# Two-block transformer kernel: the first block's moving tiles move to one byte offset, the last down projection turns its operands round

## The chip, the cores and the metric

One core of a Trainium2 chip runs the whole kernel in one launch. The metric is the device time of that core in microseconds, the median of three runs. The engines are TensorE (PE: matmul, and its weight load, PEld), VectorE (DVE), ScalarE (ACT), GpSimd (POOL) and SyncE (SP), which issues the loads.

## What is computed

Two transformer blocks in float32 on 256 tokens of width 2048. The first has adaptive scales from a vector `c`, differential and indexed sparse attention, and a gated feed-forward part of width 5632. The second adds 16 meta tokens (272 positions), neighbourhood and latent attention, and a gated feed-forward part whose gate passes a convolution over positions. Cut to the lines that bear on the change:

```python
h = rms_norm(x, g_attn_pre) * (1.0 + scale_a) + shift_a
proj = h @ w_in                                     # 2048 -> 5456
...
mixed = jnp.concatenate([diff_out, dsa_out], -1) @ w_o
x = x + gate_a * rms_norm(mixed, g_attn_post)
h = rms_norm(x, g_ffn_pre) * (1.0 + scale_f) + shift_f
ff = (silu(h @ w_gate) * (h @ w_up)) @ w_down       # 2048 -> 5632 -> 2048
x = x + gate_f * rms_norm(ff, g_ffn_post)
# second block, with 16 meta tokens ahead of x
h = h + mix @ w_out
h = h + (silu(conv(n @ w_gate_2) + conv_b) * (n @ w_up_2)) @ w_down_2
return h[:, N_META:]
```

## The kernel before

Activations lie with features on partitions: a tile `x_res[:, t, 0:256]` holds 128 features of 256 tokens. Each float32 product is made of three fast matmuls (type fp32r): with w = w_hi + w_lo and x = x_hi + x_lo the kernel sums w_hi·x_hi, w_hi·x_lo and w_lo·x_hi (lines 2115, 2116, 2117 in `dense`).

Weights come in units of four 128-row slices by 512 columns (1 MB). SP loads a unit into one of four buffers `raw`, ACT writes its rounded copy `w_hi` (line 932, `split`), DVE the rest `w_lo` = raw − w_hi (line 1462, `rest`), and PE uses the unit: four output tiles m of 128 columns, for each the slices k of the unit, for each k the three matmuls, 48 in all. `w_hi` and `w_lo` have two buffers each, so ACT, DVE and PE work on neighbouring units. In `dense` a weight slice is the stationary operand, loaded anew for every matmul, and an activation tile of 256 columns (272 or 258 in parts of the second block) is the moving one. The orders of all engines are written out by hand, with semaphores between them.

The stages in the order of time: projection in (`in1`, 43 tiles of output, 16 slices k), attention, projection out (`out1`, 16 tiles), gate and up (`mlp1`, 88 tiles), `down1` (16 tiles, 44 slices k), then the second block: `in2`, attention, `out2`, `mlp2` and `down2`.

SBUF addresses are given out by a cursor that starts at byte 2208 of each partition. The buffers `raw`, `w_hi` and `w_lo` are 8192 bytes each, and a weight slice starts at a multiple of 512 in them, so every stationary weight slice starts at 160 modulo 256 (an exception is the last, 336 columns wide part of `in1`). Before the change the moving tiles start, counted from the weights and modulo 256:

- `x_hi[:, k, :]`: rows of 272 floats (1088 bytes), so 64·k; `x_lo[:, k, :]`, behind a gap of 64 bytes: 64·k + 64. This holds for `in1`, `out1`, `mlp1` and all of the second block that uses them.
- `hid_hi[:, k, :]`: 64 for every k (rows of 1024 bytes); `hid_lo[:, k, :]`: 128 for every k.

`down2` before is another form than `dense`: the stationary operand is a half (128 tokens) of a hidden tile, the moving one a weight slice of 512 columns, so the sum of a bank is 128 tokens by 512 features. It runs four blocks of 512 features, 12 units each, with two halves per unit (lines 2796, 2797, 2798). The residual is turned by 32 transposes on PE (`turn_residual`, line 2773) in units 2 to 9 of the first block and copied by ACT to `out_tok` (line 1426); at a block's end DVE adds the sums (line 2069) and ACT issues the two stores (`give`, line 1432). The end of the kernel is so: last matmul, DVE add, store.

Of the kernel before, what the change touches and what calls it, by code (L numbers as in the profile page):

```python
# [22 lines left out]
F32R = mybir.dt.float32r  # L23
# [4 lines left out]
P = 128  # L28
D = 2048
KT = D // P  # L30
S = 256
# [9 lines left out]
PROJ1 = 5456  # L41
PROJ2 = 3904
# [89 lines left out]
BLOCKS_OUT2 = BLOCKS_NA + 4  # L132

# [3 lines left out]
FREED_OUT2 = BLOCKS_OUT2 - 11  # L137
VEC_LOADS = sum(2 if n in ("mla_q_g_2", "mla_k_g_2") else 1 for p in PACKS[1:] for n, _, _ in p)
# [89 lines left out]
def program(nc, a):  # L228
    with ExitStack() as ctx:
# [34 lines left out]
        hid_lo = place("hid_lo", [P, FT, S], F32R)  # L264
# [139 lines left out]
        res_turned, res_copied = sem("residual_turned"), sem("residual_copied")  # L404
        y_added, y_out = sem("y_added"), [sem("y_out0"), sem("y_out1")]
# [36 lines left out]
        def one(rows=P):  # L442
# [11 lines left out]
             [(0, x_res[:, t, 0:S], gain[:, 0, t:t + 1], x_hi[:, t, 0:S], x_lo[:, t, 0:S],  # L454
               mod[:, SH_A + t:SH_A + t + 1]) for t in range(KT)], True, given=x_sum)
        norm("diff", S, P, [[dout[:, h, :]] for h in range(8)],
             [(h, dout[:, h, :], lamv[:, 7:8], x_hi[:, h, 0:S], x_lo[:, h, 0:S], None) for h in range(8)], True)
# [4 lines left out]
             [(0, x_res[:, t, 0:S], gain[:, 0, t:t + 1], x_hi[:, t, 0:S], x_lo[:, t, 0:S],  # L462
# [27 lines left out]
        ROW_TILES = 13  # L490

# [426 lines left out]
        def _(act):  # L918
# [245 lines left out]
            def take_out(g):  # L1164
                act.wait_ge(h_out, g + 1)
                b, h = out_bank(g), g % 8
                dst, src = {"diff": (dout[:, h, :], b[:, 0:S]), "dsa": (x_hi[:, 8 + h, 0:S], b[:, 0:S]),
                            "na": (na_out[:, h, 0:S], b[:, S:2 * S]),
                            "mla": (mla_out[:, h, 0:S], b[:, S:2 * S])}[kind(g)]
                act.activation(dst, src, ACT.Copy).then_inc(h_taken, 1)  # L1170
# [252 lines left out]
            def take_residual(q):  # L1423

                act.wait_ge(res_turned, q + 1)
                act.activation(out_tok[:, q, :], bank[4 + q % 4][:, :], ACT.Copy).then_inc(res_copied, 1)
# [8 lines left out]
            def down2(i):  # L1435

                for j in range(1, 13 if i < 3 else 12):
                    split(3 * COLS if 8 <= j < 12 else UK * COLS, used=j - 1, tiles=0 if j == 1 else None)
                    if i == 0 and 3 <= j < 11:
                        take_residual(j - 3)  # L1440
                    elif i and j in (2, 3):
                        give(2 * i + j - 4)
                su.at += 11
                t.at += 4
            for i in range(4):
                down2(i)
# [7 lines left out]
        def _(dve):  # L1454
# [326 lines left out]
            def take_low(g):  # L1781
# [4 lines left out]
                dve.tensor_tensor(x_lo[:, 8 + h, 0:S], out_bank(g)[:, 0:S], x_hi[:, 8 + h, 0:S],  # L1786
# [275 lines left out]
            def down2(i):  # L2062
                for j in range(1, 13 if i < 3 else 12):
# [7 lines left out]
            for i in range(4):  # L2071
                down2(i)
# [3 lines left out]
        def _(pe):  # L2076
# [11 lines left out]
            def dense(units, rows, hi, lo, n, cols=None, width=COLS, step=1, last_unit=True, base=0, ready=None,  # L2088
# [38 lines left out]
                else:  # L2127
                    t.at += 4

# [199 lines left out]
            for u in range(44):  # L2329
# [9 lines left out]
                dense([K16[part]], TAIL1 if in1_width(n) < COLS else FOUR, *xs(S), S, width=in1_width(n),  # L2339
# [230 lines left out]
            def out1(i, ready=None, bank_ready=None):  # L2570
                dense(K_O, FOUR, *xs(S), S, step=2, ready=ready, bank_ready=bank_ready)
# [24 lines left out]
            def mlp1(i, tile_ready=None, ada_block=None):  # L2596
                dense(K16, FOUR, *xs(S), S, tile_ready=tile_ready,
# [4 lines left out]
                dense(K16, FOUR, *xs(S), S, base=4, bank7=None if ada_block is None else ada_block + 1)  # L2602
# [164 lines left out]
            def turn_residual(q):  # L2767

                g, half = divmod(q, 2)
                if q >= 4:  # L2770
                    pe.wait_ge(res_copied, q - 3)
                for m in range(4):
                    ins = pe.transpose(bank[4 + q % 4][:, P * m:P * m + P], x_res[:, 4 * g + m, P * half:P * half + P],
                                       ident)
                ins.then_inc(res_turned, 1)

            def down2(i):

                low_ready = hidden_ready(FT)
                for j, (k0, nk) in enumerate(K44):  # L2780
                    ps = d.at % SPLIT
                    if i == 0:
                        low_ready(j)
                        if 2 <= j < 10:
                            turn_residual(j - 2)
                    pe.wait_ge(raw_free[ur.at % RAW], ur.rounds())
                    wh, wl_ = (w[ps][:, 0:nk * COLS].rearrange("p (k c) -> p k c", k=nk) for w in (w_hi, w_lo))
                    for half in range(2):
                        if j == 0 and i < 2:
                            pe.wait_ge(bank_freed, 4 + 4 * (FREED_OUT2 + 11))  # L2790
                        elif j == 0:
                            pe.wait_ge(y_added, 2 * (i - 2) + half + 1)
                        out = bank[2 * (i % 2) + half][:, :]
# [5 lines left out]
                        if j == 11:  # L2799
                            ins.then_inc(tile_done, 2)  # L2800
                    if j < 11:
                        ins.then_inc(split_used, 1)
                    d.at += 1
                    ur.at += 1
                t.at += 4
            pe.wait_ge(up_freed, 4 + 4 * 22)
            for i in range(4):
                down2(i)
# [24 lines left out]
```

## Time and profile before

| | |
|---|---|
| median of three runs | 2579.07 us (2578.61 to 2580.59) |
| profiled execution, its own time | 2583.03 us |
| its span, first to last instruction | 2581.2 us |
| PE busy | 2475.4 us (96%), 18966 matmuls |
| DVE, ACT, POOL busy | 1439.2, 1032.2, 292.0 us |
| mean granted clock of TensorE | 0.979 of full speed |
| read from HBM | 498.04 MB, 194 GB/s over the span |

The page gives busy time per engine; a matmul's recorded time (some 0.28 us) is longer than the distance to the next one's start, since matmuls overlap in the array. What a stream of matmuls costs is therefore read from starts, or from the number of matmuls in a stretch of time.

### The profile page before, as it was taken

The numbers are of one execution on the slowest core, as the hardware profiler recorded it, in microseconds if no ns is written. First come the engines' busy times: TensorE is split into PE (matmuls) and PEld (weight loads), VectorE is DVE, ScalarE is ACT, GpSimd is POOL, SyncE is SP. The second block draws the span as 40 slices with busy tenths as digits, with TensorE's granted clock in tenths as the row PEclk, the third lists the DMA queues.
The fourth block names the chain that finished last, engine by engine and source line by source line (L and its number), as shares of the span: only waits on it lengthen the run. The fifth ranks groups of instructions, "written<-read, shape, count | busy, mean of one in ns | idle before, by whom it ended". The sixth has DMA issues, their size and how long they took to land.

```text
span 2581.2 us, 45664 instructions
## 1 busy us (share of the span) xinstructions
PE 2475.4 (96%) x18966; PEld 2296.1 (89%) x18966; DVE 1439.2 (56%) x1918; ACT 1032.2 (40%) x1332; POOL 292.0 (11%) x372
## 2 busy tenths in 40 slices
PE   6999988989999999999989998999999999999999
PEld 4999847979999999999979997778899999998877
DVE  3687657966674444444455555655655555554443
ACT  3533244344434343333334335443444444443332
POOL 5000122410100000011113002103000000000000
PEclk8999989989999999999989999999999999999999
DMA  9887864977786555555554451324455555554553
GB/s 353 290 288 268 286 211 168 337 271 237 249 294 200 184 185 189 178 185 186 179 146 149 139 160 54 126 71 131 132 188 185 179 179 179 180 185 169 193 202 131
DMA packets 263858, 504.18 MB, mean 195 GB/s; under 512 B 17152, under 2 KB 26283, under 8 KB 263467
## 3 DMA queue, kind: packets, MB, share of 16 engines
q1 hardware_dynamic: 257899, 494.97, 57.3%
q10 hardware_dynamic: 5840, 7.52, 0.9%
q8 instruction: 87, 1.43, 0.2%
q14 instruction: 32, 0.26, 0.0%
HBM read 498.04 MB, written 2.10 MB: 194 GB/s over the span
## 4 chain that ended last, share of the span: by engine, by line
PE 78%; DVE 8%; ACT 4%; issue 4%; DMA 3%; SPq 1%; ACTq 1%; POOL 1%; DVEq 0%; POOLq 0%
PE bank L2115 21%; PE bank L2117 20%; PE bank L2116 20%; ACT w_hi L932 3%; DVE w_lo L1462 3%; PE bank L2798 3%; PE bank L2796 3%; PE bank L2797 3%; PE bank L2150 1%; DMA raw<-in_w_in 1%; DVE ada_acc L1490 1%; DVE tmp L1596 1%; SPq L643 1%; PE bank L2259 1%; DMA staged<-in_w_ada 1%
## 5 line engine op out<-in xcount | busy, mean ns | idle before, releaser
L1462 DVE TENSOR_TENSOR w_lo<-raw,w_hi 128x2048 fp32r<-128x2048 f32 (+3 forms) x386 | 862.7, 2235 | 937.6 <-ACT w_hi L932 937.3
L2115 PE MATMUL bank<-x_hi,w_hi 128*128 128x256 f32 (+2 forms) x4608 | 1316.6, 286 | 37.1 <-DVE w_lo L1462 20.3
L2117 PE MATMUL bank<-x_hi,w_lo 128*128 128x256 f32 (+2 forms) x4608 | 1306.4, 283 | 0.0
L2116 PE MATMUL bank<-x_lo,w_hi 128*128 128x256 f32 (+2 forms) x4608 | 1300.7, 282 | 0.0
L932 ACT ACTIVATE w_hi<-raw 128x2048 fp32r<-128x2048 f32 (+3 forms) x386 | 718.7, 1862 | 1027.7 <-PE bank L2117 745.3
L2115 PEld LDWEIGHTS bank<-x_hi,w_hi 128*128 128x128 f32 x4608 | 872.2, 189 | 74.7 <-issue 41.3
L2116 PEld LDWEIGHTS bank<-x_lo,w_hi 128*128 128x128 f32 x4608 | 872.0, 189 | 1.2 <-issue 1.2
L2117 PEld LDWEIGHTS bank<-x_hi,w_lo 128*128 128x128 f32 x4608 | 871.8, 189 | 0.0
L2117 PE MATMUL bank<-hid_hi,w_lo 128*128 128x256 f32 x704 | 198.5, 282 | 0.0
L2115 PE MATMUL bank<-hid_hi,w_hi 128*128 128x256 f32 x704 | 196.8, 280 | 0.9 <-DVE w_lo L1462 0.9
L2116 PE MATMUL bank<-hid_lo,w_hi 128*128 128x256 f32 x704 | 197.1, 280 | 0.0
L797 POOL TENSOR_TENSOR hid_lo<-gpad,hid_hi 128x256 f32 x88 | 61.0, 726 | 996.4 <-ACT hid_hi L1417 503.2
L2796 PE MATMUL bank<-w_hi,hid_hi 128*128 128x512 f32 x352 | 138.4, 393 | 2.1 <-DVE gpad L2057 1.4
L2798 PE MATMUL bank<-w_lo,hid_hi 128*128 128x512 f32 x352 | 140.0, 398 | 0.0
L2797 PE MATMUL bank<-w_hi,hid_lo 128*128 128x512 f32 x352 | 138.0, 392 | 0.0
L2115 PEld LDWEIGHTS bank<-hid_hi,w_hi 128*128 128x128 f32 x704 | 133.7, 190 | 1.5 <-issue 1.5
L2116 PEld LDWEIGHTS bank<-hid_lo,w_hi 128*128 128x128 f32 x704 | 132.2, 188 | 0.0
L2117 PEld LDWEIGHTS bank<-hid_hi,w_lo 128*128 128x128 f32 x704 | 131.7, 187 | 0.0
L1490 DVE SCALAR_TENSOR_TENSOR ada_acc<-raw,csilu,ada_acc 128x512 f32<-128x512 f32 x120 | 97.2, 810 | 3.8 <-DMA raw<-in_w_ada 0.4
L2796 PEld LDWEIGHTS bank<-w_hi,hid_hi 128*128 128x128 f32 x352 | 66.2, 188 | 17.7 <-DVE w_lo L1462 2.0
L2797 PEld LDWEIGHTS bank<-w_hi,hid_lo 128*128 128x128 f32 x352 | 66.2, 188 | 16.2
L2798 PEld LDWEIGHTS bank<-w_lo,hid_hi 128*128 128x128 f32 x352 | 66.1, 188 | 14.3
(337 smaller groups left out, 1662.0 us busy)
## 6 DMA issues: line engine op xcount, KB each, us to landing
raw<-in_w_gate SPq DMA_DIRECT2D x88, 1024.0 KB, 5.2
raw<-in_w_up SPq DMA_DIRECT2D x88, 1024.0 KB, 5.2
raw<-in_w_ada SPq DMA_DIRECT2D x72, 1024.0 KB, 6.5
raw<-in_w_in SPq DMA_DIRECT2D x68, 1024.0 KB, 5.5
raw<-in_w_down SPq DMA_DIRECT2D x64, 1024.0 KB, 5.0
raw<-in_w_down SPq DMA_DIRECT2D x32, 768.0 KB, 4.3
beside<-in_w_ada SPq DMA_DIRECT2D x16, 1024.0 KB, 7.7
raw<-in_w_o SPq DMA_DIRECT2D x16, 1024.0 KB, 6.5
```

Of the source, the lines that this page charges most:

```text
L643: sp.dma_start(staged[4 * s + q][:, :].rearrange("p (k c) -> p k c", k=nk), src).then_inc(staged_in[4 * s + q], 16)
L797: pool.tensor_tensor(lo, gpad[:, m, 0:S], hi, ALU.subtract).then_inc(hid_low, 1)
L932: act.activation(w_hi[ps][:, 0:width], raw[slot][:, 0:width], ACT.Copy).then_inc(hi_ready, 1)
L1462: dve.tensor_tensor(w_lo[ps][:, 0:width], raw[slot][:, 0:width], w_hi[ps][:, 0:width], ALU.subtract).then_inc(raw_free[slot], 1)
L1490: ins = dve.scalar_tensor_tensor(ada_acc[:, :], w, s, ada_acc[:, :], ALU.mult, ALU.add)
L1596: dve.scalar_tensor_tensor(dst, src, gcol, spread_row(name, g, rows, n["n"]), ALU.mult, ALU.mult).then_inc(n_app, 1)
L2115: pe.matmul(out, wh[:, k, c], hi(k0 + k), start=a0, stop=False)
L2116: pe.matmul(out, wh[:, k, c], lo(k0 + k), start=False, stop=False)
L2117: ins = pe.matmul(out, wl_[:, k, c], hi(k0 + k), start=False, stop=z)
L2796: pe.matmul(out, hi, wh[:, k, :], start=j == 0 and k == 0, stop=False)
L2797: pe.matmul(out, lo, wh[:, k, :], start=False, stop=False)
L2798: ins = pe.matmul(out, hi, wl_[:, k, :], start=False, stop=j == 11 and k == nk - 1)
```

## The change

The cursor moves on 64 bytes ahead of `x_res` and no longer ahead of `x_lo`. New names `x1_hi` and `x1_lo` (`TURN` is 128), with rows of 256 floats, lie in the room of `x_hi` and `x_lo`, 128 bytes behind their start, and the first block uses these. `hid_hi` and `hid_lo` both start 128 bytes behind a base at 224, at 96 modulo 256. So `x1_hi`, `x1_lo`, `hid_hi` and `hid_lo` all start 192 bytes behind the weights modulo 256, for every k. In the second block `x_hi[:, k, :]` and `x_lo[:, k, :]` both start 64·k + 64 behind them.

`down2` becomes `dense`, as `down1` is: weights stationary, hidden tiles of 256 tokens moving, features on partitions. DVE adds each finished tile to `x_res` (`onto_residual`), PE transposes the sum (24 of 32 transposes in units 3 to 8 of the last block, 8 behind the last matmul), ACT copies a bank of 512 to `out_tok` and issues the store.

```diff
-        x_res = place("x_res", [P, KT, N2])
+        cursor[0] += 64
+        x_res = place("x_res", [P, KT, N2])
         x_hi_at = cursor[0]
         x_hi = place("x_hi", [P, KT, N2], F32R)
-        cursor[0] += 64
         x_lo_at = cursor[0]
         x_lo = place("x_lo", [P, KT, N2], F32R)
+        x1_hi = place("x1_hi", [P, KT, S], F32R, at=x_hi_at + TURN)
+        x1_lo = place("x1_lo", [P, KT, S], F32R, at=x_lo_at + TURN)
         arena = cursor[0]
-        hid_hi = place("hid_hi", [P, FT, S], F32R)
-        cursor[0] += 64
-        hid_lo = place("hid_lo", [P, FT, S], F32R)
+        hid_hi, hid_lo = (place(f"hid_{part}", [P, FT, S], F32R, at=arena + TURN + 4 * FT * S * i)
+                          for i, part in enumerate(("hi", "lo")))
+        cursor[0] += TURN + 8 * FT * S
...
@@ ACT
             def give(q):
-                act.wait_ge(y_added, q + 1)
-                g, half = divmod(q, 2)
+                half, g = Y_ORDER[q]
+                act.wait_ge(y_turned, q + 1)
+                act.activation(out_tok[:, q, :], bank[4 + q % 2][:, :], ACT.Copy).then_inc(y_copied, 1)
+                act.wait_ge(y_copied, q + 1)
                 act.dma_start(a["out"][0, P * half:P * half + P, COLS * g:COLS * g + COLS],
                               out_tok[:, q, :]).then_inc(y_out[q % 2], 16)
...
@@ DVE, down2
-                for half in range(2):
-                    q = 2 * i + half
-                    dve.wait_ge(res_copied, q + 1)
-                    dve.wait_ge(tile_done, 4 + 4 * (BLOCKS_OUT2 + 22) + 4 * i + 2 * half + 2)
-                    dve.tensor_tensor(out_tok[:, q, :], out_tok[:, q, :], bank[2 * (i % 2) + half][:, :],
-                                      ALU.add).then_inc(y_added, 1)
+                for m in range(4):
+                    onto_residual(i, m, 4 * (BLOCKS_OUT2 + 22), S)
...
@@ PE
+            xs1 = (lambda k: x1_hi[:, k, :]), (lambda k: x1_lo[:, k, :])
...
-                dense(K16, FOUR, *xs(S), S, tile_ready=tile_ready,
+                dense(K16, FOUR, *xs1, S, tile_ready=tile_ready,
...
-                    for half in range(2):
...
-                        for k in range(nk):
-                            hi, lo = (x[:, k0 + k, P * half:P * half + P] for x in (hid_hi, hid_lo))
-                            pe.matmul(out, hi, wh[:, k, :], start=j == 0 and k == 0, stop=False)
-                            pe.matmul(out, lo, wh[:, k, :], start=False, stop=False)
-                            ins = pe.matmul(out, hi, wl_[:, k, :], start=False, stop=j == 11 and k == nk - 1)
...
+            down(0, ready=hidden_ready(FT))
+            loop(2, (12, 4, 12), lambda i: down(i + 1))
+            def turn_out(j):
+                q = j - Y_FIRST
+                if not 0 <= q < 6:
+                    return
+                half, g = Y_ORDER[q]
+                pe.wait_ge(bank_freed, 4 + 4 * (FREED_ALL - 1))
+                if q >= 2:
+                    pe.wait_ge(y_copied, q - 1)
+                for m in range(4):
+                    ins = pe.transpose(bank[4 + q % 2][:, P * m:P * m + P], x_res[:, 4 * g + m, P * half:P * half + P],
+                                       ident)
+                ins.then_inc(y_turned, 1)
+            down(3, ready=turn_out)
+            pe.wait_ge(y_copied, 6)
+            for m in range(4):
+                pe.wait_ge(bank_freed, 4 + 4 * (FREED_ALL - 1) + m + 1)
+                for half in range(2):
+                    ins = pe.transpose(bank[4 + half][:, P * m:P * m + P], x_res[:, 12 + m, P * half:P * half + P], ident)
+                    if m == 3:
+                        ins.then_inc(y_turned, 1)
```

What the engines issue moves at these places. On PE at a transpose of the residual in `down2`, before (`cst` is the identity, `bank` the sum, `w_hi_54` the second buffer of `w_hi`):

```order
L2796 MATMUL bank<-w_hi_54,hid_hi 128x512
L2797 MATMUL bank<-w_hi_54,hid_lo 128x512
L2798 MATMUL bank<-w_lo_56,hid_hi 128x512
L2773 MATMUL bank<-cst,x_res 128x128 [waits hidden_low]
L2773 MATMUL bank<-cst,x_res 128x128 x3
L2796 MATMUL bank<-w_hi_53,hid_hi 128x512 [waits raw_free0]
```

and now, at the end of the program on PE:

```order
L2113 MATMUL bank<-hid_hi,w_hi_54 128x256
L2114 MATMUL bank<-hid_lo,w_hi_54 128x256
L2115 MATMUL bank<-hid_hi,w_lo_56 128x256
L2788 MATMUL bank<-cst,x_res 128x128 [waits bank_freed,y_copied]
L2788 MATMUL bank<-cst,x_res 128x128
L2788 MATMUL bank<-cst,x_res 128x128 [waits bank_freed]
```

Matmuls of 512 columns became twice as many of 256, and eight transposes, each pair behind a tile's add, now follow the last of them. On ACT at the end, before:

```order
L932 ACTIVATE w_hi_54<-raw_50 128x1536 [waits split_used,raw_loaded1]
L1432 DMA out_x<-out_tok 128x512 [waits y_added] x2
L229 UNCONDITIONAL_BRANCH [waits y_out1,y_out0]
```

and now:

```order
L938 ACTIVATE w_hi_54<-raw_50 128x1536 [waits split_used,raw_loaded1]
L1438 ACTIVATE out_tok<-bank 128x512 [waits y_turned]
L1440 DMA out_x<-out_tok 128x512 [waits y_copied]
L1438 ACTIVATE out_tok<-bank 128x512 [waits y_turned]
L1440 DMA out_x<-out_tok 128x512 [waits y_copied]
L232 UNCONDITIONAL_BRANCH [waits y_out1,y_out0]
```

A copy stands ahead of each of the last two stores, and the second copy stands behind the first store on ACT's queue.

## Rows read from the trace of the kernel before

**Rows 1.** Page, parts 1 and 2: PE's busy time, and granted clock by slices.
```profile
PE 2475.4 (96%) x18966; PEld 2296.1 (89%) x18966; DVE 1439.2 (56%) x1918; ACT 1032.2 (40%) x1332; POOL 292.0 (11%) x372
PEclk8999989989999999999989999999999999999999
```
**Rows 2.** Page, part 4: the chain that ended last, by engine and by line.
```profile
PE 78%; DVE 8%; ACT 4%; issue 4%; DMA 3%; SPq 1%; ACTq 1%; POOL 1%; DVEq 0%; POOLq 0%
PE bank L2115 21%; PE bank L2117 20%; PE bank L2116 20%; ACT w_hi L932 3%; DVE w_lo L1462 3%; PE bank L2798 3%; PE bank L2796 3%; PE bank L2797 3%; PE bank L2150 1%; DMA raw<-in_w_in 1%; DVE ada_acc L1490 1%; DVE tmp L1596 1%; SPq L643 1%; PE bank L2259 1%; DMA staged<-in_w_ada 1%
```
**Rows 3.** Stretches: in1, mlp1, down1, mlp2, down2; busy us (count), clock, DMA.
```profile
core 0: us, PE busy (x) PEld busy (x) DVE busy (x) ACT busy (x) POOL busy (x), PEclk, DMA share, GB/s
47.00:320.00 273.00, 268.29 (x2221) 251.49 (x2220) 198.72 (x268) 104.39 (x116) 22.87 (x20) 0.99 0.83 288
...
725.00:1066.00 341.00, 339.77 (x2897) 338.73 (x2896) 160.41 (x105) 135.56 (x120) 19.07 (x28) 1.00 0.61 201
1066.00:1328.00 262.00, 256.50 (x2172) 255.24 (x2171) 109.22 (x76) 94.81 (x78) 31.34 (x32) 0.99 0.51 167
...
1850.00:2327.00 477.00, 472.96 (x3958) 470.77 (x3957) 261.23 (x292) 201.43 (x246) 26.34 (x40) 1.00 0.56 181
2327.00:2578.20 251.20, 248.80 (x1089) 201.26 (x1088) 105.12 (x60) 88.83 (x60) 2.62 (x4) 1.00 0.51 175
```
**Rows 4.** PE alone in stretches within mlp1, down1, mlp2 and down2.
```profile
880.00:1040.00 160.00, 160.00 (x1366) 1.00 0.58 184
1100.00:1320.00 220.00, 219.66 (x1869) 1.00 0.50 170
1940.00:2080.00 140.00, 138.74 (x1163) 1.00 0.56 181
2404.50:2450.00 45.50, 45.50 (x198) 1.00 0.54 189
```
**Rows 5.** Timeline of PE in in1: start us, recorded us, line, operands.
```profile
97.67 0.28 PE L2115 MATMUL bank<-x_hi,w_hi 128*128 128x256 f32 x1
97.79 0.28 PE L2116 MATMUL bank<-x_lo,w_hi 128*128 128x256 f32 x1
97.90 0.28 PE L2117 MATMUL bank<-x_hi,w_lo 128*128 128x256 f32 x1
98.02 0.28 PE L2115 MATMUL bank<-x_hi,w_hi 128*128 128x256 f32 x1
...
98.72 0.28 PE L2115 MATMUL bank<-x_hi,w_hi 128*128 128x256 f32 x1
98.83 0.28 PE L2116 MATMUL bank<-x_lo,w_hi 128*128 128x256 f32 x1
98.95 0.28 PE L2117 MATMUL bank<-x_hi,w_lo 128*128 128x256 f32 x1
99.07 0.28 PE L2115 MATMUL bank<-x_hi,w_hi 128*128 128x256 f32 x1
```
**Rows 6.** Page, part 5: DVE's and ACT's work on a unit of weights.
```profile
L1462 DVE TENSOR_TENSOR w_lo<-raw,w_hi 128x2048 fp32r<-128x2048 f32 (+3 forms) x386 | 862.7, 2235 | 937.6 <-ACT w_hi L932 937.3
L932 ACT ACTIVATE w_hi<-raw 128x2048 fp32r<-128x2048 f32 (+3 forms) x386 | 718.7, 1862 | 1027.7 <-PE bank L2117 745.3
```
**Rows 7.** Waits of PE: who for whom, us in total, times, longest.
```profile
PE bank L2115 <- DVE w_lo L1462: 21.2, 27, 3.4
```
**Rows 8.** Timeline of the end: start us, recorded us, engine, line.
```profile
2577.48 0.40 PE L2798 MATMUL bank<-w_lo,hid_hi 128*128 128x512 f32 x1
2577.99 0.69 DVE L2069 TENSOR_TENSOR out_tok<-out_tok,bank 128x512 f32<-128x512 f32 x1 [1.39 <-PE bank L2798]
2578.70 0.34 ACTq L1432 DMA_DIRECT2D out_x<-out_tok  x1
```
**Rows 9.** Lines 1426, 2010 and 2773 each by itself: recorded ns min/median/max.
```profile
L1426 ACT ACTIVATE out_tok<-bank x8: 575/577/578, 2341.8 to 2381.9; 128x512 f32<-128x512 f32 x8
L2010 DVE TENSOR_TENSOR x_res<-x_res,bank x32: 406/417/427, 1657.3 to 1803.1; 128x258 f32<-128x258 f32 x32
L2773 PE MATMUL bank<-cst,x_res x32: 270/272/273, 2339.7 to 2380.6; 128*128 128x128 f32 x32
```

More of the change, by code:

```diff
@@ L41 @@
 PROJ1 = 5456
+TURN = 128
 PROJ2 = 3904
@@ L453, in program @@
         norm("attn_pre", S, D, [[x_res[:, t, 0:S] for t in range(KT)]],
-             [(0, x_res[:, t, 0:S], gain[:, 0, t:t + 1], x_hi[:, t, 0:S], x_lo[:, t, 0:S],
+             [(0, x_res[:, t, 0:S], gain[:, 0, t:t + 1], x1_hi[:, t, :], x1_lo[:, t, :],
                mod[:, SH_A + t:SH_A + t + 1]) for t in range(KT)], True, given=x_sum)
         norm("diff", S, P, [[dout[:, h, :]] for h in range(8)],
-             [(h, dout[:, h, :], lamv[:, 7:8], x_hi[:, h, 0:S], x_lo[:, h, 0:S], None) for h in range(8)], True)
+             [(h, dout[:, h, :], lamv[:, 7:8], x1_hi[:, h, :], x1_lo[:, h, :], None) for h in range(8)], True)
         norm("attn_post", S, D, [[branch_a[:, t, :] for t in range(KT)]],
@@ L461, in program @@
         norm("ffn_pre", S, D, [[x_res[:, t, 0:S] for t in range(KT)]],
-             [(0, x_res[:, t, 0:S], gain[:, 0, t:t + 1], x_hi[:, t, 0:S], x_lo[:, t, 0:S],
+             [(0, x_res[:, t, 0:S], gain[:, 0, t:t + 1], x1_hi[:, t, :], x1_lo[:, t, :],
                mod[:, SH_F + t:SH_F + t + 1]) for t in range(KT)], True, column=True)
@@ L1421, in _, with down2 @@
             loop(10, (8, 8, 0, 8, 4), lambda i: mlp2(i + 1))
-            def take_residual(q):
-                act.wait_ge(res_turned, q + 1)
-                act.activation(out_tok[:, q, :], bank[4 + q % 4][:, :], ACT.Copy).then_inc(res_copied, 1)
+            def down2(i):
+                split_block(12)
+                t.at += 4
+            loop(3, (12, 4, 0, 12, 12), down2)
             def give(q):
-                act.wait_ge(y_added, q + 1)
-                g, half = divmod(q, 2)
+                half, g = Y_ORDER[q]
+                act.wait_ge(y_turned, q + 1)
+                act.activation(out_tok[:, q, :], bank[4 + q % 2][:, :], ACT.Copy).then_inc(y_copied, 1)
+                act.wait_ge(y_copied, q + 1)
                 act.dma_start(a["out"][0, P * half:P * half + P, COLS * g:COLS * g + COLS],
                               out_tok[:, q, :]).then_inc(y_out[q % 2], 16)
[L1435 to L1446, printed above, removed]
+            for j in range(1, 12):
+                split(3 * COLS if j >= 8 else UK * COLS, used=j - 1, tiles=0 if j == 1 else None)
+                if Y_FIRST + 1 <= j < Y_FIRST + 7:
+                    give(j - Y_FIRST - 1)
             give(6)
@@ L1785, in take_low @@
                 dve.wait_ge(h_taken, g + 1)
-                dve.tensor_tensor(x_lo[:, 8 + h, 0:S], out_bank(g)[:, 0:S], x_hi[:, 8 + h, 0:S],
+                dve.tensor_tensor(x1_lo[:, 8 + h, :], out_bank(g)[:, 0:S], x1_hi[:, 8 + h, :],
                                   ALU.subtract).then_inc(h_low, 1)
@@ L2062, in down2 @@
             def down2(i):
-                for j in range(1, 13 if i < 3 else 12):
+                for j in range(1, 13):
                     rest(3 * COLS if 8 <= j < 12 else UK * COLS)
-                for half in range(2):
-                    q = 2 * i + half
-                    dve.wait_ge(res_copied, q + 1)
-                    dve.wait_ge(tile_done, 4 + 4 * (BLOCKS_OUT2 + 22) + 4 * i + 2 * half + 2)
-                    dve.tensor_tensor(out_tok[:, q, :], out_tok[:, q, :], bank[2 * (i % 2) + half][:, :],
-                                      ALU.add).then_inc(y_added, 1)
-            for i in range(4):
-                down2(i)
+                for m in range(4):
+                    onto_residual(i, m, 4 * (BLOCKS_OUT2 + 22), S)
+            loop(3, (12, 12, 0), down2)
+            for j in range(1, 12):
+                rest(3 * COLS if j >= 8 else UK * COLS)
+            for m in range(4):
+                onto_residual(3, m, 4 * (BLOCKS_OUT2 + 22), S)
         @block.tensor
@@ L2338, in _ @@
                 ur.at = in1_unit(part, n)
-                dense([K16[part]], TAIL1 if in1_width(n) < COLS else FOUR, *xs(S), S, width=in1_width(n),
+                dense([K16[part]], TAIL1 if in1_width(n) < COLS else FOUR, *xs1, S, width=in1_width(n),
                       banks=lambda m: in1_bank(u, m), lag=IN1_BANKS,
@@ L2570, in out1 @@
             def out1(i, ready=None, bank_ready=None):
-                dense(K_O, FOUR, *xs(S), S, step=2, ready=ready, bank_ready=bank_ready)
+                dense(K_O, FOUR, *xs1, S, step=2, ready=ready, bank_ready=bank_ready)
                 ada_sum(i + ADA_OUT1)
```

42 lines of the change are left out of this document (7 added, 35 removed).

## The prediction

> **What bounds the kernel now.** I read the page first, then the chain, then the time in stretches, then starts of single matmuls. PE is busy in 96% of the span [rows 1] and 78% of the chain that ended last is PE's, most of it on the three matmul lines of `dense` [rows 2]. By stretches it is clearer: in `mlp1` PE is busy for 339.77 of 341 us, in `down1` for 256.50 of 262, in `mlp2` for 472.96 of 477, in `down2` for 248.80 of 251.20 [rows 3]. DVE and ACT are busy about half of that, and DMA 0.83 in `in1`, 0.5 to 0.6 elsewhere. PE waits for the low half of the weights 21.2 us in all, in 27 places [rows 7], which are the first units of a stage. So the kernel is paced by the distance from one matmul's start to the next one's, and this distance is what the change turns on.
>
> That distance I take from counts. `mlp1`: 160 us hold 1366 matmuls, 117.1 ns each. `down1`: 220 us hold 1869, 117.7 ns. `down2` with its 512 columns: 45.5 us hold 198, one of which only reaches in, so 231.0 ns [rows 4]. The clock is granted in full there (1.00, the level of 2.4 GHz), at which 256 columns take 106.7 ns and 512 take 213.3. There are so 10 to 11 ns over the columns at 256 and 18 ns at 512, and they are what an operand's place could give back.
>
> **A pattern in these numbers.** Twelve matmuls of `in1`, one round of the four offsets that k gives, take 99.07 − 97.67 = 1.40 us, 116.7 ns each, with single distances of 0.11 and 0.12 us [rows 5]. Sixteen columns of four bytes are 64 bytes and take 6.67 ns at that clock. In these steps the distances are 17.5 (116.7 ns, `in1`), 17.66 (117.7, `down1`) and, for 512 columns, 34.65 (231.0); the columns alone are 16 and 32. The steps of 64 bytes are also those by which the tiles' offsets differ. I read this so: a start falls on a step that the addresses of the tile that streams and of the slice that loads decide, and the present layouts, whose offset changes between hi and lo or with k, mix distances near 17 and near 18. A layout with one offset for all tiles repeats after one matmul, so it would settle at 17 steps, 113.3 ns, or at 18, 120.0 ns. No row shows which of them offset 192 gives: before, it occurs for single tiles only. The bounds from rows are 106.7 ns (columns alone) below and 120 ns (the 0.12 of a single distance) above. I take 17 steps: it is nearest to the 0.11 that the present layouts also reach, and the least over the 16 that any streaming needs.
>
> **The change part by part.**
>
> *First block, moving tiles at 192.* `in1` has 43 tiles × 16 k × 3 = 2064 matmuls, of which 144 on the narrow part stay without one offset; `out1` 768, `mlp1` 4224. So 6912 matmuls × (117.1 − 113.3) ns = −26.3 us. `down1`: 2112 × (117.7 − 113.3) = −9.3 us. Can the others follow? A unit of 48 then takes 5.44 us on PE. ACT's 1.86 and DVE's 2.24 us on it [rows 6] are 4.1 in a row, and with two buffers they have a whole unit's time each. If that cover went, each unit would wait for DVE, and rows 7 would grow from 21.2 us. DMA at 0.83 would need 3% more in `in1`: still under 0.9. I cost both at nothing.
>
> *Second block, offsets of x_hi and x_lo.* Both now start at 64·k + 64, where x_hi was at 64·k. Here are some 6800 matmuls (1488 of `in2`, 288 of the latent projections, 768 of `out2`, 4224 of `mlp2`). 140 us of `mlp2` hold 1163, 120.4 ns with 256 and 258 columns mixed [rows 4]. All four offsets still occur, in other pairs. The gain or loss is a third of a step either way, 2.2 ns × 6800 = ±15 us. I take zero.
>
> *`down2` turned round.* Removed: 4 × 44 × 2 × 3 = 1056 matmuls × 231.0 ns = 244.0 us. Added: 4 × 4 × 44 × 3 = 2112 × 113.3 = 239.4 us. That is −4.7 us; the even point is 115.5 ns per matmul. 32 transposes stay, 24 of them in the stream as before; a change of bank between blocks goes the way of `down1`, which shows no gap that matters. The eight that leave the stream cost some 0.1 us each: −0.7 us. DVE's eight adds of 0.69 become 16 of about 0.42 [rows 8, 9], off the path except at the end. Behind DVE's four adds at a block's end stands `rest` of the next unit but one, which PE wants only 5 us later.
>
> *The end.* Before: the last matmul starts at 2577.48 and the span ends at 2581.2, 3.7 us: matmul 0.5, add 0.69, store 2.5 [rows 8]. Now: matmul 0.4, add 0.42, a pair of transposes 0.37, copy 0.58, issue 0.34, second copy 0.58 and its hand-over 0.1, store 2.5 [rows 8, 9], in all 5.3 us: +1.6 us. Six of the eight last transposes run beside DVE's last add.
>
> *Sum.* −26.3 − 9.3 − 4.7 − 0.7 + 1.6 = −39.4 us. From the profiled execution's own 2583.03 us that is 2543.6; this execution lies 4.0 us above the median of the runs, so against the median 2579.07 − 39.4 = 2539.7 us. I say 2540.
>
> **A rule that speaks against it.** PE's weight load and its matmul overlap throughout: in `mlp1` PEld is busy for 338.73 of 341 us [rows 3], and yet the distance is 117.1 ns and not 106.7. The Trainium skill, in "TensorE: Matmul & The Clock Gate", section "Step-by-step: what each phase is for", says that TensorE has two independent SBUF read ports, one for the moving operand and one for the weight load, so that loading the next weights takes nothing from the running matmul. By that rule the byte offset should not matter at all, and the first block keeps its time; it is the first rival below. The same page, section "Back-to-back issue gap", gives N/2.4 + 2.5 ns, 109.2 ns at 256 and 215.8 ns at 512 columns, by which turning `down2` would cost an estimated 1056 × (2 × 109.2 − 215.8) = +2.7 us; the trace has 117 and 231 ns in their place, so it does not hold for this stream.
>
> **The rivals.**
>
> *Offsets do nothing* (chance 0.17). The distance stays at 116.7 to 117.7. For it: three stretches with different offsets differ by only 1 ns [rows 4, 5]. Against: they do differ, steadily, and between stages with the same shape. First block 0, `down2` 2112 × 117.7 − 244.0 = +4.6, the rest +0.9: 2584.6; at 116.7 ns everywhere −2.8 − 2.1 + 2.5 + 0.9 = −1.5: 2577.6. That the addresses do not come out as meant is the same case.
>
> *Between the two* (0.17). A repeat of three matmuls (hi, lo, and w_lo's) at 52 steps, 115.6 ns each: −10.4 − 4.4 + 0.1 + 0.9 = −13.8 us, 2565.
>
> *18 steps, slower* (0.20). One offset fixes the bad case rather than the good one: every start meets what now only some meet. For it: single distances of 0.12 us are more frequent than those of 0.11 in rows 5. 6912 × 2.9 = +20.0, `down1` 2112 × 2.3 = +4.9, `down2` 253.4 − 244.0 = +9.4, the rest +0.9: +35 us, 2614. It decides from 117.4 ns on: below that the sum of first block and `down1` is a gain.
>
> *The second block pays* (0.04 as a case of its own). Its new pairs cost 15 us while the first block gains as forecast: 2555.
>
> **How the numbers follow.** 17 steps in the first block has 0.42. A measurement of this kernel can tell about 0.2%, 5.2 us, from no change. Faster by more than that: 0.42 + 0.17 + 0.04, and a little of "nothing": 0.64. Within it: 0.15. Slower: 0.21. The range starts at the forecast with the second block gaining its 15 us, 2525, and ends behind the case "offsets do nothing", at 2590; it leaves out the case of 18 steps, which has 0.2.
>
> **What would show it.** In the trace after, 160 us of `mlp1` should hold 1412 matmuls and 220 us of `down1` 1941 where each step is right; at 18 steps 1333 and 1833. `down2` should last 242 us, with distances as in `down1`. `in2` and `mlp2` should keep their counts within 2%. The last matmul of 256 columns should start 5.3 us ahead of the end. The forecast is wrong if the distance in `down1`, whose tiles all have one offset, stays above 115.5 ns: then `down2` loses, too. It is wrong in another way if PE's waits for `w_lo` grow by what the matmuls give back.

## The result, and the profile after

The change runs in 2566.47 us (2557.05 to 2570.09, 5 runs) against 2580.59 us before (2578.61 to 2582.36, 5 runs): ratio 0.9938, interval 0.9925 to 0.9951, so 16 us less by the ratio, with 3 us of doubt, and 14 us less by the medians. Measured twice more, beside other runs of before, it came to 0.994 (0.9923 to 0.9957) and 0.9936 (0.9918 to 0.9954). The forecast was −39.4 us, to 2540 us: the kernel did become faster and its time is in the range, but the sum overstated the gain by some 23 us. The numbers of the profile below are from one execution, which took 2557.05 us, the shortest of them all; it flatters the change by some 9 us.

The page after, part 1, beside [rows 1]:

```profile
PE 2447.0 (96%) x20022; PEld 2320.8 (91%) x20022; DVE 1438.6 (56%) x1926; ACT 1034.2 (40%) x1332; POOL 290.1 (11%) x372
```

1056 matmuls more, and PE busy for 28 us less. PE alone by stretches, after; the columns are the stretch, its length, busy us (matmuls), granted clock, DMA share and GB/s. The stretches are one in `mlp1`'s first part, one in its second, the four blocks of `down1`, one in `mlp2` and two in `down2`:

```profile
626.00:650.00 24.00, 24.00 (x206) 1.00 0.60 200
840.00:1040.00 200.00, 199.74 (x1755) 1.00 0.60 192
1060.00:1110.00 50.00, 50.00 (x443) 1.00 0.57 189
1120.00:1170.00 50.00, 50.00 (x443) 1.00 0.55 188
1175.00:1235.00 60.00, 60.00 (x512) 1.00 0.56 191
1240.00:1290.00 50.00, 50.00 (x443) 1.00 0.44 147
1920.00:2060.00 140.00, 138.83 (x1163) 1.00 0.56 180
2310.00:2360.00 50.00, 49.95 (x441) 1.00 0.56 189
2370.00:2420.00 50.00, 50.00 (x443) 1.00 0.54 184
```

A stretch counts two matmuls that only reach into it. So 50 us with 443 are 113.4 ns a matmul: this is the forecast of 17 steps, to a tenth. But the third block of `down1`, with the same code, the same tiles and the same clock, has 510 in 60 us, 117.7 ns, and so has 626 to 650 in `mlp1`. In [rows 4] `down1` had 117.7 everywhere. Where every tile is at 192, a stream (the matmuls between two pauses of PE) settles on one of two distances, a short and a long one, and on nothing between. From here on, "beat" means the mean distance that a stream holds. The change from one beat to the other comes where PE has paused, or where a stream runs on into these tiles from others, as behind the narrow part of `in1`. Timeline at the end of that third block (start us, recorded us, engine, line, operands):

```profile
1234.94 0.28 PE L2115 MATMUL bank<-hid_hi,w_lo 128*128 128x256 f32 x1
1235.06 0.28 PE L2113 MATMUL bank<-hid_hi,w_hi 128*128 128x256 f32 x1
1235.17 0.28 PE L2114 MATMUL bank<-hid_lo,w_hi 128*128 128x256 f32 x1
1235.29 0.28 PE L2115 MATMUL bank<-hid_hi,w_lo 128*128 128x256 f32 x1
1235.74 0.38 PE L2113 MATMUL bank<-hid_hi,w_hi 128*128 128x256 f32 x1 [0.17 <-DVE w_lo L1461]
1235.96 0.28 PE L2114 MATMUL bank<-hid_lo,w_hi 128*128 128x256 f32 x1
...
1236.42 0.28 PE L2115 MATMUL bank<-hid_hi,w_lo 128*128 128x256 f32 x1
1236.53 0.28 PE L2113 MATMUL bank<-hid_hi,w_hi 128*128 128x256 f32 x1
1236.64 0.28 PE L2114 MATMUL bank<-hid_lo,w_hi 128*128 128x256 f32 x1
1236.76 0.28 PE L2115 MATMUL bank<-hid_hi,w_lo 128*128 128x256 f32 x1
```

Three matmuls take 0.35 us ahead of the pause, 0.34 behind it. Held for a block of 528 matmuls, the difference, 4.4 ns a matmul, is 2.3 us.

The end after, beside [rows 8]:

```profile
2549.98 0.28 PE L2115 MATMUL bank<-hid_hi,w_lo 128*128 128x256 f32 x1
2550.00 0.97 PEld L2788 LDWEIGHTS bank<-cst,x_res 128*128 128x128 f32 x8
2550.09 1.12 PE L2788 MATMUL bank<-cst,x_res 128*128 128x128 f32 x8
2550.29 0.42 DVE L2009 TENSOR_TENSOR x_res<-x_res,bank 128x256 f32<-128x256 f32 x1 [0.60 <-PE bank L2115]
2551.14 0.60 ACT L1438 ACTIVATE out_tok<-bank 128x512 f32<-128x512 f32 x1 [7.46 <-PE bank L2788]
2551.76 0.34 ACTq L1440 DMA_DIRECT2D out_x<-out_tok  x1
2552.15 0.60 ACT L1438 ACTIVATE out_tok<-bank 128x512 f32<-128x512 f32 x1 [0.41 <-ACT out_tok L1438]
2552.78 0.34 ACTq L1440 DMA_DIRECT2D out_x<-out_tok  x1
```

From the last matmul's start to the end of the span, 2555.3, are 5.3 us: add, transposes, copy, issue, second copy, issue and store, one behind the other.

Where the time went, from the starts of the first and last matmul of each part in four traces (us):

| part | before | after | after, second trace | after, third trace | forecast of the difference |
|---|---|---|---|---|---|
| to the first matmul on `w_hi` | 43.2 | 41.9 | 46.6 | 46.8 | 0 |
| from there to `down1` | 1024.4 | 1008.7 | 1011.5 | 1011.8 | −26.3 |
| `down1` | 251.6 | 245.0 | 245.0 | 247.1 | −9.3 |
| from its end to `down2` | 1009.3 | 1008.1 | 1009.7 | 1007.6 | 0 |
| `down2` | 249.0 | 246.3 | 246.3 | 250.4 | −5.4 |
| end | 3.7 | 5.3 | 5.3 | 5.3 | +1.6 |
| span | 2581.2 | 2555.3 | 2564.3 | 2569.0 | −39.4 |

The second trace (E4 below) is 9 us longer than the first, and more than half of that, 4.7 us, comes ahead of the first matmul on `w_hi`, where PE waits for the first loads, `w_ada` among them: nothing that the change touches. The third (E11) also loses 4.1 us in `down2`, whose first and third block ran at the long distance there; its lines stand at E2.

### The profile page after: what moved, and what is told of

It reads as the page before. It is cut to its first block, busy times and chain, and to the rows that moved or that the text cites. A ratio compares the mean times of both kernels' runs of the same rounds, so it can differ in the third digit from the quotient of the medians.

```text
span 2555.3 us, 47889 instructions
## 1 busy us (share of the span) xinstructions
PE 2447.0 (96%) x20022; PEld 2320.8 (91%) x20022; DVE 1438.6 (56%) x1926; ACT 1034.2 (40%) x1332; POOL 290.1 (11%) x372
## 4 chain that ended last, share of the span: by engine, by line
PE 77%; DVE 9%; ACT 5%; issue 4%; DMA 3%; SPq 1%; POOL 1%; DVEq 0%; ACTq 0%; POOLq 0%
PE bank L2113 24%; PE bank L2114 23%; PE bank L2115 23%; ACT w_hi L938 4%; DVE w_lo L1461 3%; DMA raw<-in_w_in 2%; PE bank L2150 1%; DVE ada_acc L1489 1%; DVE tmp L1595 1%; SPq L649 1%; PE bank L2259 1%; SPq L742 1%; ACT x_hi L1049 0%; PE bank L2460 0%; POOL diag L866 0%
## 5 line engine op out<-in xcount | busy, mean ns | idle before, releaser
L2113 PE MATMUL bank<-hid_hi,w_hi 128*128 128x256 f32 x1408 | 391.1, 278 | 3.9 <-DVE w_lo L1461 2.0
L2114 PE MATMUL bank<-hid_lo,w_hi 128*128 128x256 f32 x1408 | 389.8, 277 | 0.0
L2115 PE MATMUL bank<-hid_hi,w_lo 128*128 128x256 f32 x1408 | 389.8, 277 | 0.0
L2113 PEld LDWEIGHTS bank<-hid_hi,w_hi 128*128 128x128 f32 x1408 | 265.3, 188 | 5.2 <-issue 2.8
L2114 PEld LDWEIGHTS bank<-hid_lo,w_hi 128*128 128x128 f32 x1408 | 264.4, 188 | 0.0
L2115 PEld LDWEIGHTS bank<-hid_hi,w_lo 128*128 128x128 f32 x1408 | 264.3, 188 | 0.0
L1663 DVE TENSOR_TENSOR proj<-proj,bank 128x256 f32<-128x256 f32 (+1 forms) x129 | 46.8, 415 | 8.0 <-PE bank L2115 7.6
L1049 ACT ACTIVATE x_hi<-tmp 128x258 fp32r<-128x258 f32 (+2 forms) x56 | 23.3, 423 | 67.5 <-DVE tmp L1595 67.5
L1629 DVE SCALAR_TENSOR_TENSOR acc_beside<-beside,csilu,acc_beside 128x512 f32<-128x512 f32 x60 | 46.6, 777 | 3.3 <-DMA beside<-in_w_ada 2.1
L2150 PE MATMUL bank<-raw,csilu 128*32 128x512 f32 x320 | 44.5, 633 | 3.0 <-DMA raw<-in_w_ada 2.3
L1419 ACT ACTIVATE gpad<-tmp 128x256 f32<-128x256 f32 x44 | 17.8, 404 | 37.7 <-DVE tmp L2050 37.7
```

Of the source, the lines that this page charges most:

```text
L1629: ins = dve.scalar_tensor_tensor(acc_beside[:, :], w, c_, acc_beside[:, :], ALU.mult, ALU.add)
L1663: dve.tensor_tensor(t_, t_, in1_bank(u, m)[0:rows, 0:S], ALU.add).then_inc(bank_freed, 2 if tail and m == 2 else 1)
L2113: pe.matmul(out, wh[:, k, c], hi(k0 + k), start=a0, stop=False)
L2114: pe.matmul(out, wh[:, k, c], lo(k0 + k), start=False, stop=False)
L2115: ins = pe.matmul(out, wl_[:, k, c], hi(k0 + k), start=False, stop=z)
L2150: ins = pe.matmul(ada_bank(s)[32 * k:32 * k + 32, :], csilu[:, 4 * q + k:4 * q + k + 1].broadcast_to([P, 32]), w[:, k * COLS:(k + 1) * COL ...
```

## The experiments

Each is told by its edit, what was expected and what it gave. "Before" was measured anew beside each group; its medians were 2583.72, 2584.55 and 2585.49 us.

**E1: `down2` turned round, offsets as before.**

```diff
-        cursor[0] += 64
         x_res = place("x_res", [P, KT, N2])
...
+        cursor[0] += 64
         x_lo_at = cursor[0]
...
-        x1_hi = place("x1_hi", [P, KT, S], F32R, at=x_hi_at + TURN)
-        x1_lo = place("x1_lo", [P, KT, S], F32R, at=x_lo_at + TURN)
+        x1_hi, x1_lo = x_hi[:, :, 0:S], x_lo[:, :, 0:S]
...
+        hid_hi = place("hid_hi", [P, FT, S], F32R)
+        cursor[0] += 64
+        hid_lo = place("hid_lo", [P, FT, S], F32R)
```

> Only down2 is turned round; all tiles stand where they stood before (x_hi at 64k, x_lo at 64k+64, hid_hi at 64, hid_lo at 128 behind the weights). Theory (the offset sets the distance between matmuls): down2 runs like down1 did with these offsets, 117.8 ns per matmul without exception, so 2112 x 117.8 = 248.8 us against 244.1, and with 1.6 us more at the end and about 2 us more at block boundaries the kernel is slower than before by 5 to 8 us. Rival (turning the operands round is itself the gain and the offset does nothing): the distance in down2 is below 115.5 ns and the kernel is faster than before by 3 us or more.

Measured: 2588.3 us, ratio 1.0012 (1.0001 to 1.0023): +3 us by the ratio, +4.6 by the medians, a little under the 5 to 8 expected. In the trace `down2` took 254.2 us against 249.0, plus 1.6 at the end: +6.8, as the theory has it. `down2` in this run, 2405 to 2445 us:

```profile
2405.00:2445.00 40.00, 40.00 (x342) 1.00 0.48 162
```

Two off for those that reach in, that is 117.6 ns. Over all of `down2` the mean distance without pauses was 117.8 ns. With the old offsets, turning the operands round costs.

**E2: the offsets, `down2` in its old form.** The code of before, with the layout and the `x1` names of the change.

> All offsets as in the change, down2 in its old form with 512 moving columns. Theory: the first block keeps its whole gain, 7056 + 2112 matmuls at a mean near 115 instead of 117.2 ns, about -20 us in the trace; down2 stays at 229 to 233 ns a matmul, since there the weights move and the slice that loads sits at 192 - a new place whose effect no run shows yet. The kernel is faster than before by 8 to 22 us. Rival (the gain needs down2 turned round): within 3 us of before.

Measured: 2565.7 us, ratio 0.9945 (0.9923 to 0.9966); the change in the same group 0.994. So the offsets alone give the whole gain, as far as the times can tell. The distances in `down2` with 512 moving columns:

```profile
2340.00:2530.00 190.00, 189.19 (x835) 1.00 0.57 195
```

Without pauses they average 229.0 ns, 2.1 less than before (231.1): the old form gains from the new offset too, where it is the slice that loads whose place has moved. It took 246.9 us and 3.7 at the end, together 250.6; the turned form in the first two traces of the change 246.3 and 5.3, together 251.6. But the turned form can also catch the long beat, and the old form did not in either of its traces at 192 (E2 and E10, 246.9 us both). In the third trace of the change (E11) two of four blocks were long:

```profile
2320.00:2370.00 50.00, 50.00 (x427) 1.00 0.54 178
2445.00:2495.00 50.00, 50.00 (x427) 1.00 0.51 173
```

Two off, these are 117.6 ns. Over the six traces with the turned form at 192, `down2` took 245.9 to 250.4 us, so with its end it lies 0.6 to 5.1 us above the old form. The times of whole runs (here, and E9 against E10) do not tell the two forms apart.

**E3: the second block's offsets as before.** `x_hi` at 64·k and `x_lo` at 64·k + 64, the first block's tiles at 192.

```diff
-        cursor[0] += 64
         x_res = place("x_res", [P, KT, N2])
...
+        cursor[0] += 64
         x_lo_at = cursor[0]
...
-        x1_hi = place("x1_hi", [P, KT, S], F32R, at=x_hi_at + TURN)
+        x1_hi = place("x1_hi", [P, KT, S], F32R, at=x_hi_at + TURN + 64)
```

> The change, but with x_hi of the second block again at 64k and x_lo at 64k+64 behind the weights; the first block's tiles stay at 192. In the trace of the change the second block's 256-column matmuls of mlp2 went from 117.76 to 118.23 ns, the 272-column ones of in2 from 125.16 to about 125.9, and those of 258 columns from 120.05 to 119.79. Theory: these three return to their old values, +1.2, -1.0 and -0.8 us, so the second block's offsets are worth less than 2 us and the time stays within 2 us of the change. Rival (the second block's new pairs ate a part of the gain): 5 to 15 us faster than the change.

Measured: 2562.98 us, ratio 0.9921 (0.9904 to 0.9938), 4.5 us under the change's 2567.51, but the intervals overlap. In the trace the means went back as expected: 117.76 ns at 256 columns of `mlp2` (118.23 in the change), 125.12 at 272 (125.92), 120.0 at 258 (119.8). Over 2112, some 1700 and 2880 matmuls that is −1.0, −1.3 and +0.7 us. So by the distances the second block's new pairs cost about 2 us, not the 15 of my bound. The time fell between the theory (within 2 us) and the rival (5 to 15 us faster); with intervals that overlap, it decides nothing.

**E4: the change a second time.**

> The change itself, profiled a second time. In its first trace stretches between two pauses of PE ran wholly at 113.3 ns or wholly at 117.8 ns. Theory (a beat is caught when the stream starts anew and then held until the next pause, and which one it is depends on the length of the pause): the same two distances appear and nothing between them, but other stretches have the longer one, so that the share of the longer beat differs and accounts for the difference in span between the two traces to within 2 us. Rival (the beat belongs to a place in the program): the same stretches have the same beat, and the spans differ for another reason.

Measured: 2567.51 us, ratio 0.994 (0.9923 to 0.9957). The same two distances and nothing between, but the theory's second half fell: `down1` is the same to 0.1 us, with its third block long again, and the spans differ mostly elsewhere (table above). The blocks of `down1`, first, second and third, in this run:

```profile
1067.00:1117.00 50.00, 50.00 (x444) 1.00 0.56 190
1125.00:1175.00 50.00, 50.00 (x444) 1.00 0.55 183
1184.00:1240.00 56.00, 56.00 (x478) 1.00 0.52 177
```

In a third trace (E11) the first block was long as well:

```profile
1067.00:1117.00 50.00, 50.00 (x427) 1.00 0.55 187
1125.00:1175.00 50.00, 50.00 (x444) 1.00 0.52 180
1184.00:1240.00 56.00, 56.00 (x478) 1.00 0.53 181
```

So neither the place in the program nor chance alone sets it: some streams come out the same every time, others do not. Nor does the length of the pause ahead: in E2 PE stood for the same 0.61 us between starts ahead of the third block of `down1` as in the three traces of the change, and there the third block was short and the fourth long.

**E5, E6, E7: all tiles of the first block and of both down projections at another single offset.** One number: `TURN` is 192, 0 and 64 for the offsets 0, 64 and 128.

```diff
-TURN = 128
+TURN = 192
```

> The change with one number altered: all moving tiles of the first block and of both down projections at 0 modulo 256 behind the weights, hi and lo alike, in place of 192. Theory A (one offset for all tiles is what matters, whichever it is): 113.3 ns and 117.8 ns beats as at 192, time within 5 us of the change. Theory B (192 is the good one): a longer distance. Before, the distances behind matmuls whose tile stood at 0 averaged 118.1 ns, so 9168 + 2112 matmuls x (118.1 - 114.6) = 39 us slower than the change.

> As the run before, with the tiles at 64. Theory A: within 5 us of the change. Theory B: behind tiles at 64 the distances averaged 117.4 to 119.1 ns before (the one pair of equal offsets in a row, 64 to 64 in down1, had 120.0), so 11280 x 3 to 5.4 ns = 34 to 61 us slower than the change.

> As before, with the tiles at 128. Theory A: within 5 us of the change. Theory B by single distances before: behind tiles at 128 they averaged 115.1 to 115.3 ns, the lowest of the four offsets and below the 116.7 of 192, so by them 128 would be as good as 192 or better: between 5 us faster and 8 us slower than the change.

Measured, with the mean distance of the regular matmuls in `down1` (2112 of them) from each trace:

| offset | time, us | ratio to before | distance, ns |
|---|---|---|---|
| 0 | 2611.76 | 1.0098 (1.0069 to 1.0128) | 120.0 |
| 64 | 2591.11 | 1.002 (1.0005 to 1.0035) | 117.8 |
| 128 | 2602.38 | 1.0068 (1.0045 to 1.0091) | 118.7 |
| 192 (E4) | 2567.51 | 0.994 (0.9923 to 0.9957) | 114.5 |

The same 160 us of `mlp1`, 880 to 1040, in the runs with 0, 64 and 128:

```profile
880.00:1040.00 160.00, 160.00 (x1336) 1.00 0.57 182
```
```profile
880.00:1040.00 160.00, 160.00 (x1357) 1.00 0.58 184
```
```profile
880.00:1040.00 160.00, 160.00 (x1348) 1.00 0.57 184
```

Two off for those that reach in, these are 119.9, 118.1 and 118.9 ns. At 0 nearly every distance of `down1` is 120.0 ns, eighteen steps; at 64 the beat is the 117.8 of before throughout, though made otherwise: single distances are 117 to 119 ns, where before they went 120, 118, 115. At 128 it is a round of five, 115 to 122 ns. Theory A fell: it is not one offset for all that helps, it is 192, of the four tried. Theory B's price was near for 0 (44 us over the change, 39 expected) and too high for 64 (24, against 34 to 61). And my reading of single distances, by which 128 should have been best, fell too.

These runs move the moving tiles and leave the weights, so by themselves they do not show that it is the one address against the other that counts. The narrow part of `in1` bears on that: there the tiles stand where they stand everywhere, but the weight slices start at another place for each k. In the run with offset 0 its matmuls of 128 weight columns averaged 117.8 ns, against 120.0 elsewhere; in the change 118.4, against 113.3. So the weights' address has its part.

**E8: an identity transpose ahead of a stream.**

```diff
                             if bank7 is not None and m == 3:
                                 pe.wait_ge(ada_copied, bank7)
+                            if m == 0 and begin:
+                                pe.transpose((banks(m) if banks else bank[base + m])[:, 0:P], ident, ident)
```

> The change, with one 128x128 transpose of the identity ahead of a stream's first matmul, into the bank that this matmul then overwrites: behind every group of one-column matmuls (the sums for the scales) in in1, out1 and mlp1, and at the start of every gate block and every down block, 43 transposes in all. In both traces of the change the beat after a group of one-column matmuls was the long one every time (117.8 ns, held for 46 to 238 matmuls), and after transposes or 512-column matmuls the short one. Theory (what stands directly ahead of a stream sets its beat): all these streams run at 113.3 ns; some 2900 matmuls x 4.4 ns = -13 us, less 43 x 0.2 = 9 us for the transposes and the new starts: 2 to 8 us faster than the change, and a share of short distances over 0.9 in the first block. Rival (the beat is set by the length of the pause alone): the long beat stays in half of the streams and the kernel is 5 to 10 us slower than the change.

Measured: 2560.56 us, ratio 0.9907 (0.9878 to 0.9937). `begin` is set for the streams that the expectation lists. In `mlp1`, the four streams behind a group of one-column matmuls, in the first trace of the change:

```profile
624.00:649.00 25.00, 25.00 (x215) 1.00 0.65 220
671.00:696.00 25.00, 25.00 (x214) 1.00 0.62 213
718.00:743.00 25.00, 25.00 (x214) 1.00 0.62 211
766.00:791.00 25.00, 25.00 (x215) 1.00 0.60 202
```

and with the transpose between:

```profile
624.00:643.00 19.00, 19.00 (x170) 1.00 0.69 233
671.00:689.00 18.00, 18.00 (x161) 1.00 0.67 224
718.00:736.00 18.00, 18.00 (x161) 1.00 0.65 218
764.00:783.00 19.00, 19.00 (x163) 1.00 0.66 218
```

All four were long (some 213 in 25 us); with it three of four are short (168 in 19, 159 in 18 us) and the last is long (161 in 19). These four alone prove little: without the transpose, three of them were long in E4 and only one in E11. The expectation's "every time" was one stream too many. At the starts of blocks the transpose did nothing: two of the four `down1` blocks were long, and `down1` took 247.3 us, 2.3 more than in the change. The share of distances under 115.5 ns in the first block rose to 0.74 from 0.65, not to over 0.9. Half of the theory stands. Counted over all traces with the first block at 192: of the streams directly behind sums into `ada_acc` columns, 11 in each trace, 46 of 55 were long without the transpose (E2, E3, E4, E11 and the first trace), 10 of 33 with it (E8, E9, E10). It is cleanest in the first three of each trace, in `in1`: 15 of 15 long without it, none of 9 with it. But one-column matmuls as such are not the cause: `in1` has three streams in each trace behind other one-column sums (`acc_beside`), and without the transpose all 15 of these were short.

**E9, E10, E11: the parts put together, and the change as their yardstick.** E9 is the change with the second block's offsets as before and the transpose behind the sums only. E10 is E9 with `down2` in its old form.

> The change with two edits: x_hi and x_lo of the second block as before (64k, 64k+64), and the identity transpose ahead of a stream only behind groups of one-column matmuls (in1, out1, mlp1), not at the starts of gate and down blocks. From the traces: second block -2.5 us, long beats behind the sums gone, about 1500 matmuls x 4.4 ns = -6.6 us less 16 x 0.2 us. Theory: 4 to 8 us faster than the change in this batch, and the share of short distances in the first block above 0.75. Rival (the transpose only moves the long beat to other streams): within 2.5 us of the change plus the second block's part.

> The same two edits, and down2 in its old form with 512 moving columns, the hidden tiles at 192. In the run with the offsets alone, down2 in the old form took 246.9 us and the end 3.7, in the change 246.3 and 5.3. Theory (turning the operands round gave nothing once the offsets are right): 0 to 2 us faster than the turned version of this batch. Rival (the turned form is worth something): slower than it by 2 us or more.

> The change as the yardstick of this batch, 0.993 to 0.995 of before. In its trace down1 and the long beats stand where they stood in the two traces before: third down1 block long, all streams behind one-column matmuls long; the spans' difference lies mainly in the time before the first matmul on w_hi and in the gate and up blocks.

Measured: E9 2561.4 us, 0.9913 (0.9894 to 0.9931); E10 2562.41 us, 0.9916 (0.9899 to 0.9933); the change 2568.64 us, 0.9936 (0.9918 to 0.9954). E9 and E10 are 7 and 6 us under the change by their medians, as expected, with intervals that still touch its own, so a gain is likely and not shown; between the two there is nothing to tell, as in E2. The share of short distances (under 115.5 ns) in the first block was 0.72 in E9 and 0.68 in E10, against 0.63 in E11: less than the 0.75 expected. Two of the three streams behind `acc_beside`, short in every trace without the transpose, were long in E9, and one in E8 and in E10. The rival, that the transpose partly moves the long beat elsewhere, holds for these. What E11's expectation says of the long beats is half right: the third `down1` block was long again, but four of its eleven streams behind the sums were short, three of them in `mlp1`.

## Why the prediction was right or wrong

**What bounds the kernel: right.** The distance between matmuls goes with the time in every trace. DVE, ACT and DMA followed; PE's waits for `w_lo` went from 21.2 us to 24.8 (31 waits):

```profile
PE bank L2113 <- DVE w_lo L1461: 24.8, 31, 3.5
```

E1, whose matmuls are no faster than before, has 25.5 us of them, so the faster matmuls need not be the reason. These waits do not stand at the first units of a stage alone, as I read [rows 7]: before the change ten of them, some 0.4 us each, are at the starts of blocks within `mlp2`.

**"It would settle at 17 steps, 113.3 ns, or at 18, 120.0 ns": right in both numbers, wrong in the "or".** 113.3 ns is what the tiles at 192 have when they have it, and 120.0 is what the tiles at 0 have (E5). But one layout can hold more than one beat. At 192 the second is 117.8 ns, 17.67 steps, the mean that hi at 64 and lo at 128 had before. My argument was that a layout with one offset repeats after one matmul and must so take a whole number of steps. It fails at three of the four offsets: at 64 the beat was 17.67 steps too, with single distances all near it, and at 128 it was 89 steps for five matmuls, 118.7 ns. That each start falls on a step of 6.67 ns is not borne out.

**First block at 192, −26.3 us: this is the step that failed.** I priced all 6912 matmuls at 113.3. The mean distance without pauses was 114.9 ns in the first trace, 114.8 and 115.0 in the other two, against 117.0 before (near the 117.1 of the sum): −15 us over 7056 matmuls. The part of the table, with all else in it, gives −15.7, −12.9 and −12.6. About a third of the matmuls run at 117.8. What sends a stream to the one beat or the other stays open.

**`down1`, −9.3 us:** −6.6 in two traces, −4.5 in the third, the same fault: one block in four was long, in the third trace two, at 528 × 4.4 ns = 2.3 us each.

**`down2`, −4.7 and −0.7 us:** −2.7 in two traces, +1.4 in the third. In the first, 1056 × 231.1 became 2112 × 113.7 ns, −4.0 us; in the third the mean was 115.8 ns, over the even point of 115.5 that the prediction names. And "goes the way of `down1`, which shows no gap that matters" was wrong: at each of three block borders 0.9 us passed between two starts, where the old form had 0.63, since the next tile waits for DVE's add out of its bank (1.9 us of idle time in `down2` before line 2113, released by line 2009). `down1` had such borders before the change as well, of 0.45 to 1.3 us. I looked at sums of waits, not at the borders.

**The end, +1.6 us:** +1.6, step by step as written.

**Second block, 0 ± 15 us:** about 2 us of cost (E3). The bound was seven times too wide.

**The rule on two read ports.** A matmul and a weight load that differ in nothing but the moving tile's address run at 120.0 ns (E5) and at 113.3 or 117.8 ns, with the clock granted in full in both. The Trainium skill, "TensorE: Matmul & The Clock Gate", section "Step-by-step: what each phase is for", has the two reads independent; the measurement decides, and here the address is worth up to 6%. Whether the two reads meet in SBUF, or something behind it depends on the address, these runs do not tell. The formula that the prediction took from the section "Back-to-back issue gap" of that page of the Trainium skill is there for an isolated matmul; for a stream of weight loads and matmuls the section gives some 131 ns at 512 columns. These runs have 229 to 231 ns, so neither figure fits this stream.

**The rivals.** "18 steps, slower" was the right mechanism for the wrong offset. "Between the two" had the right size, 2565 against 2566, by luck: not a steady 52 steps for three matmuls, which no trace shows, but a mix of 51 and 53 in time. That the kernel became faster was forecast for the right reason, the distance at 192; the forecast itself failed since it took the short beat for the only one.

A sum of this kind can't be held against one execution to a few us: single executions of the change spread over 18 us (2557 to 2575), and a part of that lies ahead of the first block.

## What to carry to other kernels

Where a matmul with its weight load is the whole beat, move the moving tile against the weights in steps of 64 bytes and measure each offset by its distance from start to start. The four offsets here lie between 114.5 and 120.0 ns, and single distances in a mixed layout did not rank them. Look at the distances stretch by stretch and not at their mean, since one layout can run in two beats and a short pause can change it. And measure each half of a double change by itself: of this one, the half with most lines of code was worth nothing that the times show, and by the traces cost 1 to 5 us.

## What the runs showed of the hardware that I had not expected

- One and the same stream of weight load and matmul of 256 columns holds 113.3 ns or 117.8 ns a matmul for as long as PE does not pause: up to 624 matmuls in a row. A pause can change it.
- What stands ahead of the stream has a say. Behind the sums into `ada_acc` columns the long beat came in 46 of 55 streams, behind these and a transpose in 10 of 33; behind the sums of `acc_beside`, one-column matmuls too, in none of 15. The twelve streams of `in1` that follow 512-column matmuls, the very first left out, came out alike in all eight traces with the first block at 192: short, the narrow part aside.
- The offset that is best for tiles of one offset (192) is not the one behind which single distances were shortest in a layout of mixed offsets (128).
- With 512 moving columns, the place of the slice that loads matters as well: 231.1 to 229.0 ns.
- Distances need not be whole steps of 16 columns (6.67 ns), even with one offset for all tiles: 17.67 steps at 64, 17.8 at 128.

What stays open is what chooses the beat at a start. A rule for it would be worth the remaining third of the first block, an estimated 12 us: 7056 × (115.0 − 113.3) ns. It was not found here.
